# Seven products for a fifth pair of row chunks in three down projections, with part of the weight sums on GpSimd

### Which function is being tuned?

```python
D_MODEL, SEQ, DEPTH = 1024, 256, 2
D_FF = ((8 * D_MODEL // 3 + 127) // 128) * 128      # 2816

def _swiglu(t, w_gate, w_up, w_down):
    return (jax.nn.silu(t @ w_gate) * (t @ w_up)) @ w_down

def first_block(...):
    for l in range(DEPTH):
        f = _swiglu(_rmsnorm(h, ffn1_pre_g[l]), ffn1_w_gate[l], ffn1_w_up[l], ffn1_w_down[l])
        h = h + 0.5 * _rmsnorm(f, ffn1_post_g[l])
        ...
        f = _swiglu(_rmsnorm(h, ffn2_pre_g[l]), ffn2_w_gate[l], ffn2_w_up[l], ffn2_w_down[l])
        h = h + 0.5 * _rmsnorm(f, ffn2_post_g[l])
    return h
```

### Which lines change?

Pair 3 joins the pairs computed by seven products, so that pairs 2, 3 and 4 stand side by side. The second and third operations on the weight sums move from VectorE to GpSimd. One of the four activation sums (its high and low part) is kept in the second token half of the even block of `hhi` and `hlo`, which the seven products do not read; `ahi` and `alo` then hold three sums per pair. The fold's first copy moves from VectorE to ScalarE.

```diff
--- before.py
+++ after.py
@@ -37,7 +37,7 @@
 CAUSAL = 3 * P
 
 GROUPS = FF // 256
-SEVEN = (2, 4, 6, 8)
+SEVEN = (2, 3, 4, 6, 8)
 NS = len(SEVEN)
 VB = 344
 GB = 384
@@ -209,7 +209,7 @@
                 with ExitStack() as m:
                     wsum = sb("wsum", [P, 4, 512], F32, m)
                     asum = sb("asum", [P, 4, P], F32, m)
-                    ahi, alo = sb("ahi", [P, NS, 4, P], F32R, m), sb("alo", [P, NS, 4, P], F32R, m)
+                    ahi, alo = sb("ahi", [P, NS, 3, P], F32R, m), sb("alo", [P, NS, 3, P], F32R, m)
             with ExitStack() as i:
                 hbuf_a = [sb(f"hbuf_a{n}", [P, TT, 256], F32, i) for n in range(2)]
                 cs = [sb(f"cs{n}", [P, TT, 256], F32, i) for n in range(2)]
@@ -627,11 +627,25 @@
                 for n in range(2, FT):
                     if f and n % 2 == 0 and n // 2 - 1 in SEVEN:
                         x = seven_of(f, n // 2 - 1)
-                        pool.wait_ge(ahi_done, x + 1)
-                        pool.tensor_tensor(alo[:, x % NS, :, :], asum[:, :, :], ahi[:, x % NS, :, :].bitcast(F32), ALU.subtract)\
-                            .then_inc(alo_done, 1)
+                        pool.wait_ge(ahi_done, 2 * x + 2)
+                        pool.wait_ge(clo_done, wide(f, n - 2) + 1)
+                        pool.tensor_tensor(hlo[:, n - 2, ts[1]], asum[:, 0, :], hhi[:, n - 2, ts[1]].bitcast(F32), ALU.subtract).then_inc(alo_done, 1)
+                        pool.tensor_tensor(alo[:, x % NS, :, :], asum[:, 1:4, :], ahi[:, x % NS, :, :].bitcast(F32), ALU.subtract).then_inc(alo_done, 1)
                     pool.wait_ge(chi_done, wide(f, n) + 1)
                     pool.tensor_tensor(hlo[:, n, :], hid_f[n % 2][:, :], hhi[:, n, :].bitcast(F32), ALU.subtract).then_inc(clo_done, 1)
+                if f:
+                    for q in SEVEN:
+                        other_weight_sums(seven_of(f, q))
+            def other_weight_sums(x):
+                odd = raw[ck.slot(ck.seven[x] + 1)]
+                pool.wait_ge(wsum_done, 3 * x + 1)
+                if x:
+                    pool.wait_ge(lo_ready, halves_done(ck.seven[x - 1] + 3))
+                    pool.wait_ge(folded, 10 * (x // NS))
+                pool.tensor_tensor(wsum[:, 2, :], odd[:, half[0]], wsum[:, 0, :], ALU.subtract).then_inc(wsum_done, 1)
+                pool.wait_ge(wsum_done, 3 * x + 2)
+                pool.tensor_tensor(wsum[:, 3, :], odd[:, half[1]], wsum[:, 2, :], ALU.subtract).then_inc(wsum_done, 1)
+
             for l in range(LAYERS):
 
                 ffn(2 * l)
@@ -744,7 +758,9 @@
                     if f and n % 2 == 0 and n // 2 - 1 in SEVEN:
                         x = seven_of(f, n // 2 - 1)
                         act.wait_ge(asum_done, 4 * x + 4)
-                        act.activation(ahi[:, x % NS, :, :], asum[:, :, :], ACT.Copy).then_inc(ahi_done, 1)
+                        act.wait_ge(clo_done, wide(f, n - 2) + 1)
+                        act.activation(hhi[:, n - 2, ts[1]], asum[:, 0, :], ACT.Copy).then_inc(ahi_done, 1)
+                        act.activation(ahi[:, x % NS, :, :], asum[:, 1:4, :], ACT.Copy).then_inc(ahi_done, 1)
                     act.wait_ge(gu_step, 3 * i + 2)
                     act.activation(sgf[n % 2][:, :], gate_f[n % 2][:, :], ACT.Silu).then_inc(silu_done, 1)
                     act.wait_ge(w_used, a + 2)
@@ -759,6 +775,12 @@
                 act.preload_act_table(ACT.Sqrt)
                 if f == 0:
                     memory(n0 + 4 * GROUPS)
+                if f:
+                    e = ck.seven[seven_of(f, SEVEN[-1])]
+                    split_to(e + 6)
+                    act.wait_ge(lo_ready, halves_done(e + 3))
+                    act.wait_ge(w_used, e + 1)
+                    act.activation(wsum[:, 0, :], bank[0][:, :], ACT.Copy).then_inc(folded, 1)
                 split_to(n0 + ffn_chunks(f) - TAIL - 1 + SLOTS)
 
             def memory(d):
@@ -1224,28 +1246,23 @@
         def _(dve):
             split = [0]
 
-            def weight_sums(x):
+            def first_weight_sums(x):
                 e = ck.seven[x]
                 for c in (e, e + 1):
                     dve.wait_ge(w_loaded[ck.slot(c)], ck.loads(c))
                 if x:
-                    dve.wait_ge(lo_ready, halves_done(ck.seven[x - 1] + 3))
+                    dve.wait_ge(lo_ready, halves_done(ck.seven[x - 1] + 2))
                     dve.wait_ge(folded, 10 * (x // NS))
                 at = ck.slot(e) * CW
                 dve.tensor_tensor(wsum[:, 0:2, :].rearrange("p a n -> p (a n)"), raw_all[:, at + 512:at + 512 + CW], raw_all[:, at:at + CW],
-                                   ALU.subtract).then_inc(wsum_done, 1)
-                odd = raw[ck.slot(e + 1)]
-                dve.wait_ge(wsum_done, 3 * x + 1)
-                dve.tensor_tensor(wsum[:, 2, :], odd[:, half[0]], wsum[:, 0, :], ALU.subtract).then_inc(wsum_done, 1)
-                dve.wait_ge(wsum_done, 3 * x + 2)
-                dve.tensor_tensor(wsum[:, 3, :], odd[:, half[1]], wsum[:, 2, :], ALU.subtract).then_inc(wsum_done, 1)
+                                  ALU.subtract).then_inc(wsum_done, 1)
 
             def split_to(c):
 
                 for n in range(split[0], min(c + 1, CHUNKS)):
                     w = ck.width(n)
                     if n - 1 in ck.seven:
-                        weight_sums(ck.seven.index(n - 1))
+                        first_weight_sums(ck.seven.index(n - 1))
                     dve.wait_ge(hi_ready, n + 5)
                     dve.tensor_tensor(wlo[n % SLOTS][:, 0:w], unsplit(n, w), whi[n % SLOTS][:, 0:w].bitcast(F32),
                                       ALU.subtract).then_inc(lo_ready, 1)
@@ -1364,7 +1381,7 @@
                 a12, a22 = hid_f[1][:, 0:P], hid_f[1][:, P:TOK]
                 dve.wait_ge(hid_done, i + 1)
                 if x:
-                    dve.wait_ge(alo_done, x)
+                    dve.wait_ge(alo_done, 2 * x)
                 dve.tensor_tensor(asum[:, 0, :], a21, a22, ALU.add).then_inc(asum_done, 1)
                 dve.tensor_tensor(asum[:, 2, :], a11, a21, ALU.subtract).then_inc(asum_done, 1)
                 dve.wait_ge(asum_done, 4 * x + 1)
@@ -1382,10 +1399,6 @@
                 def add_bank(x, n, y):
                     dve.tensor_tensor(wsum[:, x, :], bank[n][:, :], wsum[:, y, :], ALU.add).then_inc(folded, 1)
 
-                split_to(e + 5)
-                dve.wait_ge(w_used, e + 1)
-                dve.wait_ge(lo_ready, halves_done(e + 3))
-                dve.tensor_copy(wsum[:, 0, :], bank[0][:, :]).then_inc(folded, 1)
                 split_to(e + 6)
                 dve.wait_ge(w_used, e + 2)
                 dve.wait_ge(folded, done + 1)
@@ -2171,7 +2184,9 @@
                     return moving3(bank[dst][:, :], xh, xl, c, s, start, stop)
 
                 def hidden_sum(n):
-                    return ahi[:, x % NS, n, :], alo[:, x % NS, n, :]
+                    if n == 0:
+                        return hhi[:, even, ts[1]], hlo[:, even, ts[1]]
+                    return ahi[:, x % NS, n - 1, :], alo[:, x % NS, n - 1, :]
 
                 start_chunk(e)
                 if start:
@@ -2179,7 +2194,7 @@
                 product(0, hhi[:, even, ts[0]], hlo[:, even, ts[0]], e, half[0], start, stop).then_inc(w_used, 1)
                 start_chunk(o)
                 product(4, hhi[:, odd, ts[0]], hlo[:, odd, ts[0]], o, half[1], False, stop)
-                pe.wait_ge(alo_done, x + 1)
+                pe.wait_ge(alo_done, 2 * x + 2)
                 product(5, *hidden_sum(3), o, half[0], False, stop).then_inc(w_used, 1)
                 start_chunk(sums)
                 product(3, *hidden_sum(0), sums, half[0], start, stop)
```

### What does the profiler show before the change?

The page is one execution under the profiler, slowest core; times in us unless marked ns, Lnnn a source line. Parts: engine busy times, 40 slices in busy tenths (PEclk is TensorE's granted clock), DMA queues, the critical chain, the costliest instruction groups (busy, mean ns, idle before and its releaser), DMA issues.

```text
span 1837.2 us, 29020 instructions
## 1 busy us (share of the span) xinstructions
PE 1822.0 (99%) x10909; PEld 1625.8 (88%) x10909; DVE 1372.0 (75%) x2184; ACT 1115.8 (61%) x1924; POOL 222.5 (12%) x170
## 2 busy tenths in 40 slices
PE   9999999999999999999999999999999999999998
PEld 7888999998888878888999888887889998989997
DVE  7775757787787888878777778878768765768764
ACT  7664554556666566656555657665557654757653
POOL 0220001110033003300111102310002210001210
PEclk9999999999999999999999999999999999999999
DMA  8775575455576557655654548655747655537652
GB/s 247 216 217 183 172 194 163 146 154 186 172 226 185 182 166 225 191 177 160 192 173 142 194 147 230 185 176 168 218 138 218 188 196 155 169 115 205 202 191 103
DMA packets 436042, 333.88 MB, mean 182 GB/s; under 512 B 25402, under 2 KB 381504, under 8 KB 435904
## 3 DMA queue, kind: packets, MB, share of 16 engines
q1 hardware_dynamic: 435440, 331.57, 59.5%
q10 hardware_dynamic: 464, 0.47, 0.1%
HBM read 330.91 MB, written 1.05 MB: 181 GB/s over the span
## 4 chain that ended last, share of the span: by engine, by line
PE 94%; DVE 4%; ACT 1%; issue 1%; DMA 0%; SPq 0%; DVEq 0%; ACTq 0%
PE bank L1982 16%; PE bank L1959 14%; PE bank L1961 14%; PE bank L1960 14%; PE bank L1970 7%; PE bank L1984 7%; PE bank L1971 7%; PE bank L1972 7%; PE bank L1988 2%; DVE wlo L1250 1%; PE bank L1981 1%; DVE wsum L1383 1%; PE bank L2324 0%; PE bank L2390 0%; PE bank L2395 0%
## 5 line engine op out<-in xcount | busy, mean ns | idle before, releaser
L1250 DVE TENSOR_TENSOR wlo<-raw,whi 128x1024 fp32r<-128x1024 f32 (+3 forms) x634 | 748.7, 1189 | 224.5 <-ACT whi L676 217.8
L676 ACT ACTIVATE whi<-raw 128x1024 fp32r<-128x1024 f32 (+3 forms) x634 | 636.6, 1014 | 282.0 <-PE bank L1961 198.9
L1982 PE MATMUL bank<-U,whi 128*128 128x512 f32 x1280 | 439.1, 395 | 0.0
L1984 PE MATMUL bank<-U,wlo 128*128 128x256 f32 x1120 | 314.5, 281 | 0.0
L1970 PE MATMUL bank<-U,whi 128*128 128x256 f32 x1024 | 289.1, 282 | 0.0
L1972 PE MATMUL bank<-U,wlo 128*128 128x256 f32 x1024 | 285.9, 279 | 0.0
L1971 PE MATMUL bank<-U,whi 128*128 128x256 f32 x1024 | 285.9, 279 | 0.0
L1982 PEld LDWEIGHTS bank<-U,whi 128*128 128x128 f32 x1280 | 230.2, 188 | 42.5 <-issue 0.2
L1959 PE MATMUL bank<-whi,U 128*128 128x384 f32 (+2 forms) x592 | 218.9, 370 | 0.1
L1984 PEld LDWEIGHTS bank<-U,wlo 128*128 128x128 f32 x1120 | 210.1, 188 | 6.9
L1961 PE MATMUL bank<-wlo,U 128*128 128x384 f32 (+2 forms) x592 | 211.1, 357 | 0.0
(11 more groups left out here) (334 smaller groups left out, 2571.7 us busy)
## 6 DMA issues: line engine op xcount, KB each, us to landing
raw<-in_ffn_w_up SPq DMA_DIRECT2D x351, 256.0 KB, 3.5
raw<-in_ffn_w_down SPq DMA_DIRECT2D x264, 256.0 KB, 2.9
raw<-in_ffn_w_gate SPq DMA_DIRECT2D x175, 256.0 KB, 3.4
raw<-in_w_gate SPq DMA_DIRECT2D x128, 192.0 KB, 2.9
raw<-in_w_in SPq DMA_DIRECT2D x80, 256.0 KB, 3.4
raw<-in_a_w_in SPq DMA_DIRECT2D x48, 256.0 KB, 3.2
raw<-in_w_mem_kv SPq DMA_DIRECT2D x32, 256.0 KB, 3.2
raw<-in_w_out SPq DMA_DIRECT2D x32, 256.0 KB, 3.1
```

The costliest lines, as they stand in the source:

```text
L676: act.activation(whi[n % SLOTS][:, 0:w], unsplit(n, w), ACT.Copy).then_inc(hi_ready, 1)
L1250: dve.tensor_tensor(wlo[n % SLOTS][:, 0:w], unsplit(n, w), whi[n % SLOTS][:, 0:w].bitcast(F32), ALU.subtract).then_inc(lo_ready, 1)
L1982: ins = pe.matmul(dst, wh, u2[:, k, :], start=(k == 0), stop=(k == KT - 1))
L1984: pe.matmul(dst[:, 0:TOK], wl, uhi[:, k, :], start=False, stop=False)
```

### How fast was the old version?

| | before |
|---|---|
| median of three runs | 1839.88 us |
| profiled execution, device time | 1839.19 us |
| its span | 1837.2 us |
| TensorE matmul busy | 1822.0 us (99%) |
| VectorE busy | 1372.0 us (75%) |
| ScalarE busy | 1115.8 us (61%) |
| GpSimd busy | 222.5 us (12%) |
| mean granted TensorE clock | 0.999 |

### Faster or slower?

New time over old: 1.0092, so slower.

| | before | after |
|---|---|---|
| median, same chip | 1839.58 us | 1856.62 us |
| profiled execution, device time | 1839.19 us | 1855.80 us |
| its span | 1837.2 us | 1854.0 us |
| mean granted TensorE clock | 0.999 | 0.997 |

The changed kernel takes 1.0092 of the time before (95% interval 1.0079 to 1.0104), 17.0 us more, from medians of four runs each. The forecast was 1843 us, range 1837.5 to 1850.

The account below looks back on a forecast made before the run. The prediction took the kernel to be bound by TensorE, busy for 99% of the span. From 1839.9 us it took 2.0 us for nine matmuls and added 5 us of stalls: 1843 us, range 1837.5 to 1850.

Parts of the forecast that it names:

- at most 0.5 us is lost at the fold: At the fold, with its copy moved to ScalarE: the waits hang on later adds, so at most 0.5 us is lost.
- The clock: TensorE's granted clock: the forecast has no term for it.
- both engines block each other: GpSimd's two subtractions beside VectorE: 3.6 us for both, partly slowed by VectorE; VectorE's low part stays at 1.22 us.
- the loop between neighbouring short pairs would take 7.9 us against 4.76 us of TensorE work: Shared weight sums of pairs 2, 3 and 4: a serial loop longer than TensorE's work, two turns falling behind by about 6 us.
- TensorE would stand 1 to 2.5 us before the last chunk of pair 4, three times, 5 us in all: Pair 4 in each of three projections: TensorE stands for the delay left after absorption, adding 5 us.
- slots and the early start of pair 2 absorb 4 to 5 us of delay before: Pairs 2 to 4: six weight slots and pair 2's early start absorb some 4 to 5 us of about 6 us.
- the copy moved to ScalarE frees nothing: The fold's first copy: moving it off VectorE frees nothing that TensorE waits for; the 2.7 us of waits hang on later adds.
- the fifth pair is worth 2.0 us: Pair 3 by seven products in three projections: nine 128x512 matmuls fewer on TensorE, 2.0 us, the whole gain.

### Why was the prediction wrong?

The main cause of the 17.0 us is that two of the three weight-sum operations of each short pair (a pair computed by seven products) run on GpSimd. With them back on VectorE alone the same five pairs took 1835.5 us, 4.2 us less than before; with them on GpSimd 1856.6 us. They make VectorE late with the low parts, for two reasons that the traces show: VectorE and GpSimd did their subtractions in turn and not at the same time, and VectorE takes its chunks in order and cannot go round a late sum.

**That at most 0.5 us is lost at the fold** is the step that failed. The forecast reckoned the loop for two turns between neighbouring short pairs and stopped there, so that VectorE would recover over the ordinary pairs behind them; it had no sum for that. In the trace the chain over an ordinary pair runs from the first sums over two GpSimd subtractions, ScalarE's high part and four low parts, 10.86 us, against 10.20 us for TensorE. So the delay of pair 4 is not given back but grows by 0.66 us in each of two turns, and it reaches the fold at the end of the projection: TensorE's waits for the fold rose from 2.7 to 8.5 us. With all sums on VectorE the same distance is 8.94 us, VectorE does recover, and the waits for the fold are 1.7 us. Four pairs without neighbours but with GpSimd's sums showed this step alone: no wait for low parts inside the projection, 7.0 us at the fold, 1844.0 us.

**The clock** was put at nothing, without a reason. Behind a wait in each projection the granted clock stood at 1.2 instead of 2.4 GHz for about 3 us, which cost 1.7 us each and 5.1 us in all.

**That both engines block each other** was priced as a slower GpSimd only. The forecast took 3.6 us for two GpSimd subtractions and left VectorE's operations at their old durations. Between pairs 3 and 4 the two took 3.5 us, as the first began while VectorE was idle (1.29 us); in the other turns they took 4.4 us. At the same time VectorE's low part of the sums rose from 1.22 to 1.71 us in the median. If both subtractions took 1.29 us, the chain over an ordinary pair would be about 9.1 us, under TensorE's 10.20 us, by an estimate from these rows: it is the blocking, and not GpSimd's own speed, that puts it above. A run with all sums on VectorE, in which GpSimd did two subtractions that nobody in the loop waited for, took 1853.6 us, 17.5 us above the same kernel without them. The blocking alone can thus be dear. How much of the 21.2 us between the kernels with and without GpSimd's sums is blocking and how much latency stays open, because VectorE in that run also had the two sums to make.

The Trainium skill, "SBUF — State Buffer", section "Who interferes with whom", has this as a rule: a VectorE instruction with two SBUF inputs contends with a GpSimd instruction that reads SBUF, the shared port pair being an exclusive lock, and the order of issue decides who waits. The traces agree: a low part of VectorE, begun while GpSimd was at work, took 1.96 instead of 1.22 us and ended 1.08 us after GpSimd's end. Of the speed, the Trainium skill, "GPSIMD Engine Reference", section "8. Key points", says: "For elementwise work, the DVE is structurally ~2× faster." The rows agree: 1.29 us alone against VectorE's 0.69 us.

**That the loop between neighbouring short pairs would take 7.9 us against 4.76 us of TensorE work** was right for pair 3 to pair 4, 7.70 us (the forecast's own terms add up to 7.8 us). From pair 2 to pair 3 the first sums lay 9.15 us apart, but 8.33 us also with all sums on VectorE, so GpSimd lengthened that turn by 0.8 us only.

**That TensorE would stand 1 to 2.5 us before the last chunk of pair 4, three times, 5 us in all** was right: it stood there for 1.8 us three times. With short waits beside these, its waits for low parts came to 7.0 us. That slots and the early start of pair 2 absorb 4 to 5 us of delay before was an estimate of the forecast, and no run tested it.

**That the copy moved to ScalarE frees nothing** was wrong in the useful direction. Four pairs with VectorE's sums, which keep of the change only this copy and the shared activation sum, took 1838.3 us, 2.0 us less than before (95% interval 0.4 to 3.7 us), and TensorE's waits for the fold fell from six with 2.7 us to three with 1.7 us. The forecast's reason, that these waits hang on later adds of the fold, doesn't fit this, if it is the copy that shortened them. The two parts weren't run apart, so that it is the copy is argued from where the waits shrank, and not shown. With the copy alone put back into the change, the time was about 3 us longer.

**That the fifth pair is worth 2.0 us** was right: five pairs against four, both with VectorE's sums, differ by 0.0011 of 1840 us, 2.0 us. The two were measured on different chips and their intervals overlap, so this is the size of the difference and no sharp test of it.

The whole: -2.0 us by nine matmuls and -2.0 us by the fold, against +21.2 us by GpSimd's sums. Of the latter the traces show 7.0 us of waits for low parts, 8.5 - 1.7 = 6.8 us more at the fold and 5.1 us by the clock, 18.9 us. The rest lies in the restarts: around a wait the starts of the matmuls lose 0.27 us more than the wait that is printed, and the change has 13 such waits in its projections where the kernel with VectorE's sums has 3, about 2.7 us, which makes 21.6 us.

A check on the cause is how late VectorE is. From the first sums of pair 2 to those of pair 8 in the first changed projection passed 32.9 us with the sums on VectorE, 34.6 us with one operation on GpSimd, 37.9 us with GpSimd busy for nobody, and 38.6 us in the change. The times were 1835.5, 1840.9, 1853.6 and 1856.6 us. Three times the delay against the first is 5.1, 15.2 and 17.2 us; with the clock's loss of 0, 3.4 and 5.1 us added (one stretch at 1.2 GHz in none, in two and in three projections), 5.1, 18.6 and 22.3 us. Measured, each against the kernel before on its own chip, are 4.9, 17.5 and 21.2 us.

### What carries over to other kernels?

Before work moves from VectorE to GpSimd, look for a row of either whose duration has two values for one shape. Here GpSimd's subtraction took 1.3 or 2.2 us before the change already; the longer value contained a wait for VectorE, and VectorE waits for GpSimd as well. Where an engine feeds TensorE in order, reckon every distance of its loop to the end of the stage, not only the tightest: a distance of 10.9 us against 10.2 us never gives a delay back. A wait of 2 us may cost nearly 4 us, as TensorE's clock can halve behind it (1.7 us here) and the restart costs 0.27 us.

### What did the runs show of the hardware?

- VectorE and GpSimd, both with two inputs in SBUF, worked in turn wherever their subtractions met in the stretches read here. With GpSimd busy from 616.33 to 617.37, a VectorE subtraction of 128x512 begun at 616.36 ended at 617.92; alone it took 0.69 us.
- TensorE's clock did not fall behind every long wait. In the first changed projection it fell behind waits of 0.25 and 1.83 us, and not behind one of 2.33 us at the fold, where the matmuls went on 0.227 us apart. In the third it was the other way round: it stayed at 2.4 GHz behind 0.26 and 1.84 us and fell behind 2.56 us at the fold. In the run with GpSimd busy for nobody, TensorE waited 2.49 us at the same place of all three projections, and the clock fell behind the first and the third of these waits and not behind the second. The traces don't settle why.
- In the run with GpSimd busy for nobody, its 128x512 subtraction with output and both inputs in one buffer took 1.04 us; with inputs from two buffers the fastest took 1.29 us.
